# Two token tiles on one set of merge weights, gate rows on two partitions, and a reordered opening in an eight-core encoder block

**Profiler page.** How to read it: one execution, slowest core, us unless ns; L and a number is a source line. 1 busy time by engine, 2 the same in 40 slices (tenths; PEclk the granted TensorE clock), 3 DMA queues, 4 the chain that set the end, 5 groups by cost and what they waited for, 6 DMA issues and landing times.

```text
span 1485.9 us, 23808 instructions; the slowest of 8 cores (1470.3 to 1485.9 us)
## 1 busy us (share of the span) xinstructions
PE 1410.5 (95%) x6624; PEld 640.7 (43%) x6624; DVE 1016.9 (68%) x1539; ACT 882.9 (59%) x1313; POOL 293.5 (20%) x552
## 2 busy tenths in 40 slices
PE   0699999989999899999999999999999999999996
PEld 0444444434444344444444444444444444444442
DVE  1467997867678566877578766877668875777514
ACT  2336887855686347883488536883388735873211
POOL 2111122311222011221022211231112211121113
PEclk9999999989999899999999999999999999999998
DMA  9999678978999853466435663457534574335621
GB/s 202 191 183 204 165 161 149 157 200 238 238 201 247 262 197 148 138 206 204 148 144 187 202 212 119 148 171 236 196 118 174 189 221 156 130 142 168 198 74 71
DMA packets 64720, 263.51 MB, mean 177 GB/s; under 512 B 21712, under 2 KB 21840, under 8 KB 45264
## 3 DMA queue, kind: packets, MB, share of 16 engines
q1 hardware_dynamic: 52608, 215.59, 43.3%
q0 software_dynamic: 11408, 44.30, 19.4%
q10 hardware_dynamic: 576, 2.10, 0.5%
HBM read 262.76 MB, written 39.32 MB: 203 GB/s over the span
## 4 chain that ended last, share of the span: by engine, by line
PE 87%; DMA 9%; issue 1%; DVE 1%; ACT 1%; POOL 0%; SPq 0%; DVEq 0%; ACTq 0%; POOLq 0%
PE bank L706 59%; PE bank L805 9%; PE bank L799 7%; PE bank L821 7%; DMA ring_s<-wm 2%; PE bank L776 2%; PE bank L785 2%; DMA cst_s<-cst 2%; DMA wsc<-ring_s 2%; DMA ring_s<-wada 2%; DMA ring_s<-wsc 2%; PE bank L748 1%; PE pst L735 0%; PE bank L816 0%; ACT hT_s L890 0%
## 5 line engine op out<-in xcount | busy, mean ns | idle before, releaser
L706 PE MATMUL bank<-hT_s,ring_s 128*128 128x512 bf16 x4096 | 913.5, 382 | 7.1 <-DMA ring_s<-wsc 5.4
L706 PEld LDWEIGHTS bank<-hT_s,ring_s 128*128 128x128 bf16 x4096 | 402.9, 98 | 498.3 <-issue 37.7
L1142 DVE SCALAR_TENSOR_TENSOR vbuf_s<-rbuf_s,cst_s,vbuf_s 128x512 f32<-128x512 f32 x240 | 180.2, 751 | 92.7 <-ACT rbuf_s L922 74.9
L899 ACT ACTIVATE pbuf_s<-bank 128x512 f32<-128x512 f32 x64 | 38.2, 597 | 197.4 <-PE bank L706 195.3
L805 PE MATMUL bank<-prg_s,ring_s 128*128 128x512 bf16 x640 | 148.7, 379 | 0.0
L1390 POOL TENSOR_TENSOR merged_s<-ubuf_s,gbuf_s 128x512 bf16<-128x512 f32 x64 | 93.5, 1460 | 180.3 <-DVE gbuf_s L1226 175.2
L821 PE MATMUL bank<-wout_s,merged_s 128*128 128x512 bf16 x512 | 118.0, 386 | 0.0
L937 ACT ACTIVATE vbuf_s<-bank,cst_s 128x512 f32<-128x512 f32 x80 | 62.1, 777 | 82.9 <-PE bank L706 79.3
L799 PE MATMUL bank<-pa_s,ring_s 128*128 128x512 bf16 x448 | 106.1, 380 | 0.0
L1197 DVE TENSOR_TENSOR_SCAN trb_s<-ab_s,hst_s,tib_s 128x512 f32<-128x512 f32 x80 | 101.1, 1273 | 0.2 <-DVE tib_s L1187 0.2
L805 PEld LDWEIGHTS bank<-prg_s,ring_s 128*128 128x128 bf16 x640 | 62.7, 98 | 75.6 <-issue 0.6
(11 more groups left out here) (136 smaller groups left out, 1707.8 us busy)
## 6 DMA issues: line engine op xcount, KB each, us to landing
ring_s<-wsc SPq DMA_DIRECT2D x82, 1024.0 KB, 7.0
ring_s<-wsc SPq DMA_DIRECT2D x48, 1088.0 KB, 5.2
xb_s<-x SPq DMA_DIRECT2D x59, 512.0 KB, 6.2
ring_s<-wm POOLq DMA_DIRECT2D x16, 1088.0 KB, 14.3
out<-vbuf_s SPq DMA_DIRECT2D x28, 512.0 KB, 8.2
ring_s<-wall POOLq DMA_DIRECT2D x11, 1024.0 KB, 33.7
wsc<-ring_s SPq DMA_DIRECT2D x9, 1024.0 KB, 11.6
wsc<-ring_s SPq DMA_DIRECT2D x8, 1088.0 KB, 10.9
```

The source lines that it names most:

```text
L706: ins = e.matmul(bk[:, :], lhsT=ws[:, o:o + 128], rhs=hT[i % 2][:, kc, :], start=(kc == 0), stop=(kc == 7))
L1142: e.scalar_tensor_tensor(out=v_, in0=rb_[:, t:t + TT], scalar=cst[:, C_RGW + 4 * j + t:C_RGW + 4 * j + t + 1], in1=v_, op0=ALU.mult, op1=A ...
```

**Starting point.**

| what | value |
|---|---|
| three runs | 1472.7, 1475.75 and 1718.52 us |
| the profiled execution: its own time | 1487.48 us |
| the profiled execution: span of its slowest core | 1485.9 us |
| spans of its eight cores | 1470.3 to 1485.9 us |
| granted TensorE clock, mean of a core | 0.982 to 0.992 |
| busy share of TensorE, VectorE, ScalarE, GpSimd | 95%, 68%, 59%, 20% |
| TensorE busy in 550 to 1300 us | 750 us of 750 |
| TensorE busy in 300 to 350 us, granted clock | 42.65 us, 0.91 |
| TensorE busy in 450 to 500 us, granted clock | 44.56 us, 0.93 |
| VectorE filling the spread copies `slr` in the opening | 3.34 us, from 40.26 us on |
| DMA busy share in 60 to 150 us, in 400 to 500 us | 1.00, 0.94 to 0.99 |

**Task.**

```python
mod = c_act @ w_ada[l] + b_ada[l]                       # (B, 3D)
shift, scale, gate = jnp.split(mod, 3, axis=-1)
h = _rmsnorm(x, g_norm[l]) * (1.0 + scale[:, None, :]) + shift[:, None, :]
z = h @ w_in[l]                                         # (B, S, P_IN)
sc_b, sc_c, sc_v, sc_g, rg_v, rg_g, m_a, m_b = jnp.split(z, split_idx, axis=-1)
u = _causal_dwconv(sc_c * sc_v, sc_conv_w[l], sc_conv_b[l])
y_a = (sc_b * u * jax.nn.silu(sc_g)) @ sc_w_out[l]       # (B, S, D)
v = _causal_dwconv(rg_v, rg_conv_w[l], rg_conv_b[l])
y_rg = _rg_lru(v, rg_w_a[l], rg_b_a[l], rg_w_x[l], rg_b_x[l], rg_lambda[l])
y_b = (y_rg * jax.nn.silu(rg_g)) @ rg_w_out[l]           # (B, S, D)
g_a = jax.nn.sigmoid(m_a + b_merge[l, 0])
g_b = jax.nn.sigmoid(m_b + b_merge[l, 1])
merged = g_a * y_a + g_b * y_b
x = x + gate[:, None, :] * (merged @ w_out[l])
return _rmsnorm(x, g_final)
```

**Modification.** Tile 1's steps Z and Y now read the M pieces of tile 0, and all eight A pieces are shared; a list `PAIR` interleaves Z and Y of both tiles, with tile 0 three pieces ahead, so tile 1's merged values need a buffer of their own, which is ring slot 3 (slot 4 already holds tile 1's `pa`, and then its output tiles). Every cast piece is cast once and saved. Tile 2's steps (`THIRD`) run after it without Z and Y between them. The gate rows are computed for 2 partitions instead of 128, stored to DRAM and loaded back to all partitions. Some element-wise steps of tiles 0 to 2 move to GpSimd, and the constants are loaded ahead of x, with the silu of c before the first norms. The order strings follow the new lists and are not shown.

```diff
+MERGED_1 = 3
+PA_1 = 4
+UB_POOL = (0, 1, 2)
+PA_POOL = (0, 1, 2)
+PRG_POOL = (2,)
...
-H0 = ("A0 B0 a0 b0 A1 B1 a1 b1 R0 R1 A2 B2 a2 b2 A3 B3 R2 G0 a3 b3 R3 G1 R4 G2 A4 B4 R5 G3 a4 b4 R6 G4 "
-      "A5 B5 R7 G5 a5 b5 R8 G6 A6 B6 R9 G7 A7 B7 G8 G9")
-H2 = ("r0 r1 Z0 r2 Z1 Y0 g0 r3 Y1 g1 r4 Z2 g2 Y2 r5 Z3 g3 r6 Y3 g4 Z4 r7 g5 Y4 r8 Z5 g6 Y5 r9 Z6 g7 P0 P1 Y6 g8 V0 Z7 P2 g9 V1 P3 Y7 "
-      "L0 a6 O0 T0 L1 b6 O1 T1 L2 a7 O2 T2 L3 O3 T3 b7")
+OPEN = ("A0 B0 a0 b0 A1 B1 a1 b1 R0 R1 A2 B2 a2 b2 R2 G0 R3 G1 A3 B3 a3 b3 R4 G2 R5 G3 A4 B4 a4 b4 R6 G4 R7 G5 A5 B5 a5 b5 "
+        "R8 G6 R9 G7 V0 r0 G8 r1 G9 A6 B6 a6 b6 V1 r2 g0 r3 g1 A7 B7 r4 g2 r5 g3")
+PAIR = ("Z0 r6 g4 Y0 r7 g5 Z1 r8 g6 Y1 r9 Z2 g7 Y2 g8 a7 b7 g9 z0 Z3 y0 Y3 z1 y1 Z4 Y4 P0@2 P1@2 z2 y2 Z5 Y5 z3 y3 Z6 Y6 "
+        "P2@2 P3@2 z4 y4 Z7 T0@2 Y7 T1@2 L0 L1 z5 T2@2 y5 T3@2 O0 O1 L2 L3 R0@2 O2 R1@2 O3 z6 y6 G0@2 z7 y7")
+THIRD = ("R2 A0 B0 P0 R3 G1 L0@1 O0@1 R4 A1 B1 G2 P1 R5 L1@1 O1@1 A2 B2 G3 R6 P2 A3 B3 G4 R7 P3 A4 B4 G5 R8 A5 B5 T0 G6 R9 A6 T1 B6 G7 "
+         "A7 T2 G8 B7 T3 G9")
+FOURTH = ("R0 L2@1 L3@1 R1 O2@1 Z0 O3@1 R2 Y0 Z1 G0 R3 Y1 G1 R4 Z2 G2 Y2 R5 Z3 G3 R6 Y3 G4 Z4 R7 G5 Y4 R8 Z5 G6 Y5 R9 Z6 G7 P0 P1 Y6 "
+          "G8 Z7 P2 G9 P3 Y7")
...
+LEND = {5: [("A", 0, j) for j in range(4)],
         6: [("A", 0, j) for j in range(8)] + [("R", 0, q) for q in range(5)],
-        7: [("A", 0, j) for j in range(8)] + [("R", 0, q) for q in range(5)]}
+        7: [("A", 0, j) for j in range(5)] + [("M", 0, 0), ("M", 0, 4)]}
...
-    p += [("K", 0, 0), ("K", 0, 1), ("K", 0, 2), ("ADA", 0, 3), ("T", 0, 3), ("K", 0, 3), ("T", 1, 3)]
+    p += [("K", 0, 0), ("K", 0, 1), ("K", 0, 2), ("T", 0, 3), ("T", 1, 3), ("ADA", 0, 3), ("K", 0, 3)]
...
-    add(H0, 0, 0, 1)
-    add(H2, 0, 0, 2)
-    for i in range(2, NT):
-        add(MIXR, i, i - 1, i + 1)
+    add(OPEN, None, 0, 0)
+    add(PAIR, None, 0, 0)
+    add(THIRD, 2, 1, 3)
+    for i in range(3, NT):
...
-        return ("A", 0 if i == 1 and j < NSHARE else i, j)
+        return ("A", 0 if i == 1 else i, j)
     if k in "ZY":
-        return ("M", i, j)
+        return ("M", 0 if i == 1 else i, j)
...
-    return is_cast(key) and key[0] not in ("ada", "gt") and not (is_late(key) and key[1] == 0)
...
+        def fits(k, key):
+            if k >= NSLOT:
+                return key in LEND[k]
+            return k != MERGED_1 or key[0] != "M" or key[1] > 0
...
+            if it == ("O", 1, 3):
+                after[MERGED_1] = [("oo", 2 * (self.n[it] + 1))]
+                after[PA_1] = [("d_out_r0", 32), ("d_out_r1", 32)]
+                free += [MERGED_1, PA_1]
+                pump()
...
+                for engine, letter in (("ACT", "c"), ("POOL", "h"), ("DVE", "p"), ("POOL", "k"), ("POOL" if i in UB_POOL else "ACT", "u"), ("DVE", "u")):
...
+                for engine, letter in (("ACT", "g"), ("DVE", "g"), ("DVE", "b"), ("POOL" if i in PA_POOL else "DVE", "a")):
...
+                                       ("POOL", "z"), ("POOL" if i in PRG_POOL else "DVE", "y" if i in PRG_POOL else "o")):
...
+    rowsb = sb([128, 3, D], F32, "rowsb")
+    gatebc = rowsb[:, 0:2, :]
+    gfin = rowsb[:, 2, :]
...
         def gate_rows(it):
             pc = it[2]
             ws = weights(it)
-            w.wait_ge("slr", 1)
-            for b in range(2):
-                bk = fresh("gate", 2 * pc + b)
-                for kc in range(8):
-                    m = (b * 8 + kc) * 128
-                    ins = e.matmul(bk[:, :], lhsT=slr[:, m:m + 128], rhs=ws[:, kc * 512:(kc + 1) * 512], start=(kc == 0), stop=(kc == 7))
-                ins.then_inc(sems["gate"], 1)
-        def out_mm(bk, s, hh, kcs):
+            w.wait_ge("slb", 1)
+            bk = fresh("gate", pc)
+            for kc in range(8):
+                ins = e.matmul(bk[0:2, :], lhsT=slb[:, kc, :], rhs=ws[:, kc * 512:(kc + 1) * 512], start=(kc == 0), stop=(kc == 7))
...
-        def gate_sum(it, b):
+        def gate_sum(it):
             pc = it[2]
-            w.wait_ge(*pl.lent_until[7])
+            row = x_of(("V", 0, 0))[0:2, pc * 512:(pc + 1) * 512]
             w.wait_ge(*x_sem(("V", 0, 0)))
-            w.wait_ge("gate", 2 * pc + b + 1)
-            c = slice(pc * 512, (pc + 1) * 512)
-            e.tensor_tensor(out=gatebc[:, b, c], in0=bank_of("gate", 2 * pc + b)[:, :], in1=x_of(("V", 0, 0))[:, c],
-                            op=ALU.add).then_inc(sems["gate_sum"], 1)
+            w.wait_ge("gate", pc + 1)
+            e.tensor_tensor(out=row, in0=bank_of("gate", pc)[0:2, :], in1=row, op=ALU.add).then_inc(sems["gate_sum"], 1)
 
         def gate_half():
-            w.wait_ge("gate_sum", 4)
-            flat = gatebc[:].rearrange("p b n -> p (b n)")
-            e.tensor_scalar(out=flat, in0=flat, scalar1=0.5, scalar2=None, op0=ALU.mult).then_inc(sems["gatebc"], 1)
+            row = x_of(("V", 0, 0))[0:2, :]
+            w.wait_ge("gate_sum", 2)
+            e.tensor_scalar(out=row, in0=row, scalar1=0.5, scalar2=None, op0=ALU.mult).then_inc(sems["gate_half"], 1)
 
         def c_silu():
             w.wait_ge("d_ct", 16)
...
-        def c_copies():
-            w.wait_ge("ident", 1)
-            w.wait_ge("c_silu", 2)
-            e.memset(ones, 1.0).then_inc(sems["ones"], 1)
-            w.wait_ge("ones", 1)
-            for b in range(2):
-                for kc in range(8):
-                    m = (b * 8 + kc) * 128
-                    ins = e.tensor_scalar(out=slr[:, m:m + 128], in0=ones, scalar1=slt[:, kc * 2 + b:kc * 2 + b + 1], scalar2=None, op0=ALU.mult)
-            ins.then_inc(sems["slr"], 1)
...
+        def keep_rows():
+            w.wait_ge("gate_half", 1)
+            e.dma_start(out=grow_d, in_=x_of(("V", 0, 0))[0:2, :]).then_inc(sems["d_grow"], 16)
+        def spread_rows():
+            w.wait_ge("d_grow", 16)
+            given_back(w, 7)
+            e.dma_start(out=gatebc.rearrange("p b n -> p (b n)"),
+                        in_=grow_d.rearrange("b n -> (b n)").partition_broadcast(128)).then_inc(sems["d_gatebc"], 16)
```

More of the change, by code:

```diff
@@ L82 @@
[L82 to L85, removed]
@@ L92 @@
[L92 to L95, removed]
@@ L298, in place_groups @@
                 group(it, "ada", 26)
+            elif it == ("T", 1, 3):
+                group(it, "tr2", 4)
+                tp, ta = tp + 1, ta + 2
+                taken[self.bank[("tr2", 0)]] = ("hT_act", ta)
+                self.tev[it] = (tp, ta, td)
             elif k == "T" and i < 2:
@@ L352, in release_of @@
         k = it[0]
-        kind, per = {"ADA": ("ada", 1), "V": ("gate", 2), "R": ("rg", 1), "B": ("zb", 1), "Y": ("yb", 1)}[k]
+        kind, per = {"ADA": ("ada", 1), "V": ("gate", 1), "R": ("rg", 1), "B": ("zb", 1), "Y": ("yb", 1)}[k]
         return kind, (self.n[it] + 1) * per
@@ L366, in place_pieces, with pump @@
         self.saved = {}
-        self.lent_until = {}
-        count, saves, after = {}, {}, {6: ("tr", self.tev[("T", 1, 3)][0]), NSLOT - 1: ("ya", 16)}
+        self.given_back = {}
+        count, saves, after = {}, {}, {6: [("tr", self.tev[("T", 1, 3)][0])]}
         nxt = 0
-        def pump(now):
+        def fits(k, key):
+            if k >= NSLOT:
+                return key in LEND[k]
+            return k != MERGED_1 or key[0] != "M" or key[1] > 0
+        def pump():
             nonlocal nxt
@@ L374, in pump @@
                 key = wanted[nxt]
-                fit = [k for k in free if k < NSLOT or key in LEND[k]]
+                fit = [k for k in free if fits(k, key)]
                 if not fit:
@@ L383, in pump @@
                 self.landed[key] = (name, count[name])
-                self.loads.append((key, k, after.get(k), saves.get(k, 0), now))
+                self.loads.append((key, k, list(after.get(k, ()))))
                 nxt += 1
-        pump(0.0)
+        pump()
         for it in self.prog:
             key = piece_of(it)
-            now = self.time[it][1]
+            if it == ("Y", 1, 0):
+                assert MERGED_1 in free
+                free.remove(MERGED_1)
             if key is not None:
@@ L399, in place_pieces @@
                     k = self.slot[key]
-                    after[k] = self.release_of(it)
-                    if k >= NSLOT:
-                        self.lent_until[k] = after[k]
-                    free.append(k)
[L404 to L407, removed]
+                    after[k] = [self.release_of(it)]
+                    if saves.get(k):
+                        after[k].append((f"d_save{k}", saves[k]))
+                    if k >= NSLOT or k == MERGED_1:
+                        self.given_back.setdefault(k, [])[:] = after[k] if it[1] < 2 else self.given_back[k]
+                    free.append(k)
+                    pump()
+            if it == ("O", 1, 3):
+                after[MERGED_1] = [("oo", 2 * (self.n[it] + 1))]
+                after[PA_1] = [("d_out_r0", 32), ("d_out_r1", 32)]
+                free += [MERGED_1, PA_1]
+                pump()
```

(118 more changed lines are left out.)

198 lines of the change are left out of this document (105 added, 93 removed).

**Predicted.** TensorE was taken to bound the kernel, so only its waits and excess work in the first 560 us could be won: 6 + 4 + 7 + 5.5 + 2 - 8 = 16.5 us of 1475.75, about 1460 us, range 1445 to 1476 us.

**After the run.** New time over old: 0.991, so faster.

| | before | after |
|---|---|---|
| median of all the kernel's runs | 1477.18 us (4 runs, one of 1718.52) | 1462.21 us (4 runs, 1461.33 to 1464.46) |
| median without the run of 1718.52 us | 1475.75 us (1472.7 to 1478.61) | 1462.21 us |
| ratio, with its 95% interval | | 0.991, 0.9896 to 0.9925 |
| profiled execution: own time, span of its slowest core | 1487.48 us, 1485.9 us | 1461.33 us, 1459.4 us |
| spans of the eight cores in the profiled execution | 1470.3 to 1485.9 us | 1455.1 to 1459.4 us |

The change is worth 13.5 us (1475.75 to 1462.21), and by the interval of the ratio 11 to 15 us.

The account below looks back on a forecast made before the run.

Parts of the forecast that it names:

- The start, counted as 6 us: First matmul's 40.3 us wait shrinks by over 10 us with constants loaded first; weights then limit it; 6 us gained.
- The gate rows, counted as 4 us: Two batches of 16 gate-row matmuls, 3.6 and 5.1 us, become half as many, saving 4 us.
- the wait for their second piece, 7 us: TensorE's 7.1 us wait for the second gate piece goes, since that piece now comes well ahead.
- The reload wait, 5.4 us: In the third tile, TensorE's 5.4 us wait for a reload should go because M and A pieces are shared.
- The prediction's count: Sharing the M and A pieces was said to drop eleven casts and two reloads.
- The clock, 2 us: Some clock lost around the gate-piece and reload waits, 0.91 and 0.93 granted, comes back: about 2 us.
- The loss, counted as 8 us: 8 us of new waits: last four M pieces through four shared-part slots, and tile 2's reloads through three slots.
- its worst case: Last four M pieces each 6 us late, tile 2's denser VectorE and GpSimd work costs 10 us: about 1485 us.

**Why the prediction was right, and which of its steps were not.**

The forecast was 1460 us with 1445 to 1476 us; the kernel took 1462.2 us, 13.5 us less than before, ratio 0.991 (0.9896 to 0.9925). The gains were mostly sized right, 24.5 us in the forecast and some 23 us in the traces. The loss to set against them was forecast as 8 us and came to 9.7 us, but from other engines than the forecast named, so the closeness of the total is in part luck.

**Main cause.** The largest gain is that TensorE waits much less for weights: its waits for DMA from 70 us on fell from 12.7 to 1.8 us in the mean of the cores, 6.9 us of that the wait for the second gate piece and 4.8 us the wait for a reload. With the earlier start (7.2 us) and 16 matmuls less (3.5 us) it outweighs 9.7 us of new waits for VectorE and ScalarE. The small parts do not carry the gain by themselves: a kernel with only the new opening order and the new gate rows took 1483.2 us, about 6 us more than the kernel before timed along with it (1476.9 us). Nor do the new lists with the shared pieces: without the steps moved to GpSimd the kernel took 1482.5 us, again some 6 us more than the kernel before (1477.1 us there), and the waits for VectorE and ScalarE grew to 23.0 us; part of that can be the untuned places to which these steps went back. It is the new lists and GpSimd's help together. That fewer transfers matter is shown too: with every M cast issued a second time the kernel took 1503 us, 41 us more, and on one core 37.6 us of waits for M pieces came back. What no run separates is how much of the 10.9 us comes from the eleven casts that are gone and how much from the new places in the list.

**The start, counted as 6 us.** The step said that the constants ahead of x let TensorE begin over 10 us earlier and that full DMA engines take part of it back. The first matmul came 17 us earlier and the first group on a whole weight piece 7.2 us, so the size was right. What took the rest back was not the weights but x itself: TensorE then waits 11.5 us for the norm of x, whose load lands after 28 us. And the order of the constants is the smaller part of it: with the old order in the changed kernel that group came 2.0 us later (63.3 instead of 61.3 us) and the time was 1465.0 us, 1 to 3 us more. The copies of the silu that fell away give 3.3 us: with the new gate rows alone, which need no copies, the group came at 65.2 us instead of 68.5. The kernel before spent 3.3 us of VectorE on these copies in the middle of the start, which the prediction's sum left out.

**The gate rows, counted as 4 us, and the wait for their second piece, 7 us.** Both are gone in the changed kernel: 1.89 us twice instead of 3.62 and 5.08, and no wait. The prediction gave the right reason for the second: the piece comes well ahead. In the kernel before its cast of 23.6 us is issued at 294.1 us and TensorE wants it at 310.7 us; in the changed kernel it is issued at 174.3 us and first used at 207.5 us. What the step did not see is that the 4 us depend on the place in the list as well. With the new gate rows alone, the pieces as late as before, the kernel took 1485.8 us, about 8 us more than the kernel before: the rows arrive after the output projection wants them, and VectorE waits 3.5 us for them and 10.9 us for the x tile behind them.

**The reload wait, 5.4 us.** It went. In the kernel before it is the end of a cast of 20.1 us, a save of 24.1 us and a reload of 22.6 us that follow one another, and in the changed kernel no reload is waited for. The prediction's count is off by its own terms: eleven casts went (32 to 21), but not two reloads. Tile 1 needs two less, three A pieces that tile 2 used to cast again are reloads now, and the trace has 131 instead of 130.

**The clock, 2 us.** The mean granted clock rose from 0.992 to 0.995. In 300 to 350 us, where TensorE waited for a gate piece, it was 0.90 to 0.93 before and is 0.98 to 1.00 now. On cores 0 to 3, 1.9 us of the shorter sum of matmuls are not explained by the 16 that are gone. This part was about right.

**The loss, counted as 8 us.** This is the step that failed. It said that the last four M pieces and tile 2's reloads through three slots would come late. They hardly did: all waits for DMA are 1.8 us in the mean, none for a reload, and on the slowest core the cast of M4 came 0.7 us late and one other M cast 1.8 us late. M4's cast landed in 11.1 us, below the 14.3 us that the sum was made with, and the 52 matmuls between, 11.7 us by the prediction's own price (it wrote 11.5), nearly covered it. The loss of 9.7 us came from VectorE and ScalarE instead: on the slowest core 4.3 us for a copied chunk that the recurrence's gate matmuls read, 2.9 us for the recurrence's output, 2.0 us for the transposed input of tile 3.

The sign of it stood in the diff. Six of tile 0's sixteen Z and Y steps now stand between tile 1's first recurrent step and its last gate step `g9`, where it was fifteen, and tile 1's first Y, which needs the recurrence's output, stands only 32 matmuls behind `g9` (`g9 z0 Z3 y0`). The wait of 2.9 us stands at that Y, at 297 us, and the others for VectorE at tile 0's and tile 1's gate steps, between 136 and 273 us; VectorE is busy 48.1 of 50 us in 200 to 250 us. That the closer steps cause these waits is argued from these places, and no run puts the old spacing back. The prediction named denser work for VectorE only in its worst case and only in tile 2, where TensorE in fact lost nothing (busy 50.0 of 50 us in 450 to 500 us), and it never priced the move to GpSimd, without which the kernel was about 20 us slower.

**What to carry to other kernels.**

Before you count a removed transfer as a gain, look at the next engine in line: dropping weight traffic was worth nothing here (1482.5 us) until GpSimd took part of the elementwise work (1462.2 us). A load moved to the front of a queue wins only up to the next load that the same step needs: the constants landed 23 us sooner, and the first work on a whole weight piece came 2 us sooner in the changed kernel and 5 us in the kernel before. A detour through DRAM costs nothing when it ends ahead of its use (10 us here) and cost about 8 us when it ended behind it.

**What the runs showed of the hardware.**

GpSimd's help slows VectorE, but only some of its instructions. Groups of VectorE in 100 to 550 us (times, busy us, mean ns), first in the changed kernel, where GpSimd is busy 41% of that stretch, then in the same kernel with the moved steps back on ScalarE and VectorE, where it is 24%:

```profile
L1202 DVE SCALAR_TENSOR_TENSOR vbuf_s<-rbuf_s,cst_s,vbuf_s 128x512 f32<-128x512 f32 x96 | 85.5, 890 | 19.0 <-ACT rbuf_s L973 11.6 <-DVE vbuf_s L1202 0.5
...
L1233 DVE SCALAR_TENSOR_TENSOR sgb_s<-sgb_s,bank 128x512 f32<-128x512 f32 x32 | 21.7, 677 | 3.3 <-ACT sgb_s L1004 3.3
```
```profile
L1201 DVE SCALAR_TENSOR_TENSOR vbuf_s<-rbuf_s,cst_s,vbuf_s 128x512 f32<-128x512 f32 x87 | 67.6, 776 | 13.6 <-ACT rbuf_s L972 7.4
...
L1232 DVE SCALAR_TENSOR_TENSOR sgb_s<-sgb_s,bank 128x512 f32<-128x512 f32 x30 | 20.4, 678 | 1.7 <-ACT sgb_s L1003 1.7
```

The taps, which read two tensors from SBUF, take 890 instead of 776 ns beside the busier GpSimd, some 11 us over 96 of them. The same kind of instruction with one of its inputs in PSUM stays at 677 and 678 ns. The Trainium skill's page "SBUF — State Buffer", section "Who interferes with whom", says that a VectorE instruction with two SBUF inputs contends with a GpSimd instruction that reads SBUF, and that one with at most one SBUF input does not (outside some faster modes). The two rows agree with it. The 20 us or so that GpSimd's steps are worth are thus net of this loss.

The cores of one run also drew together. Their spans lay within 4.3 us in the changed kernel's profiled execution and within 10 us in the kernel with only the new opening order. The waits for DMA differ from core to core (6.9 to 18.0 us before the change), and those for VectorE and ScalarE less (9.5 to 12.4 us after it). Since the slowest core sets the time, taking a wait for DMA away can be worth a little more than its mean: the time stood some 6 us above the mean span of a core in the kernel before and 5 us in the changed one.
